# Output projection of a hybrid decoder layer: one block after another, or skewed over iterations

**Trace summary.** One profiled execution on the slowest core, in us unless ns is written; L12 is line 12 of the kernel. 1 busy time (PEld: TensorE's weight loads), 2 busy tenths in 40 slices (PEclk: granted clock), 3 DMA queues, 4 the chain that ended last, 5 costly groups with the idle time before them and its releaser, 6 DMA issues.

```text
span 2276.7 us, 31991 instructions; the slowest of 8 cores (2251.5 to 2276.7 us)
## 1 busy us (share of the span) xinstructions
PE 1368.4 (60%) x10608; PEld 811.1 (36%) x10608; DVE 1026.1 (45%) x2181; ACT 713.8 (31%) x1000; POOL 388.8 (17%) x422
## 2 busy tenths in 40 slices
PE   2374665666457668778767655555642678888400
PEld 0142332344245346446445323333321334344200
DVE  1332434444477666656555533333344122222376
ACT  1311221222135447557547421111110122222233
POOL 1000000000123323322222310000001122222231
PEclk8677776888657878888789875555565899999755
DMA  9828774667436667788778854445213785876595
GB/s 168 176 46 133 118 127 84 122 109 103 121 122 179 204 207 226 222 231 244 214 223 252 230 149 100 99 97 111 74 52 106 263 307 173 270 237 196 187 287 183
DMA packets 85269, 384.29 MB, mean 169 GB/s; under 512 B 15986, under 2 KB 28991, under 8 KB 64372
## 3 DMA queue, kind: packets, MB, share of 16 engines
q0 software_dynamic: 51744, 287.61, 51.9%
q1 hardware_dynamic: 33364, 94.65, 12.2%
HBM read 494.89 MB, written 105.42 MB: 264 GB/s over the span
## 4 chain that ended last, share of the span: by engine, by line
PE 37%; DVE 22%; DMA 20%; issue 11%; ACT 7%; SPq 1%; DVEq 1%; POOL 1%; ACTq 0%; POOLq 0%
PE pb L131 32%; DMA s_A<-wbscr,s_A 5%; PE pb L135 5%; DVE s_W L163 5%; DMA s_A<-cache_v,s_xn 5%; DMA s_A<-w_ada 4%; DVE s_W L174 3%; DVE s_A L163 3%; DVE s_W L160 2%; ACT s_sq L146 2%; ACT s_A L146 2%; ACT s_W L146 2%; DVE s_A L169 2%; DMA s_W<-h2scr,s_A 1%; DMA s_xt<-xp 1%
## 5 line engine op out<-in xcount | busy, mean ns | idle before, releaser
L131 PE MATMUL pb<-s_A,s_W 128*128 128x129 bf16 (+2 forms) x4024 | 702.8, 329 | 168.3 <-DVE s_W L163 59.2
L131 PEld LDWEIGHTS pb<-s_A,s_W 128*128 128x128 bf16 (+1 forms) x4024 | 341.5, 108 | 517.1 <-issue 357.8
L146 ACT ACTIVATE s_W<-pb,s_cst 128x1024 bf16<-128x1024 f32 (+1 forms) x288 | 302.7, 1065 | 189.0 <-PE pb L131 176.3
L135 PE MATMUL pb<-s_idb,s_W 128*128 128x128 bf16 x1668 | 147.8, 242 | 156.9 <-ACT s_A L146 69.1
L146 ACT ACTIVATE s_W<-pb 128x512 f32<-128x512 f32 (+2 forms) x195 | 116.0, 595 | 391.4 <-PE pb L131 281.8
L146 ACT ACTIVATE s_A<-pb 128x1024 bf16<-128x1024 bf16 (+3 forms) x161 | 123.3, 766 | 316.8 <-PE pb L131 271.3
L131 PE MATMUL pb<-s_W,s_A 128*128 128x256 bf16 (+2 forms) x1088 | 185.4, 310 | 50.3 <-DVE s_W L174 47.1
L131 PE MATMUL pb<-s_A 64*128 64x256 bf16 (+3 forms) x1315 | 182.1, 324 | 37.2 <-DVE s_A L160 18.0
L174 DVE CAST s_W<-s_A 128x2048 bf16<-128x2048 f32 x128 | 156.3, 1223 | 105.8 <-DMA s_A<-cache_v,s_xn 59.0
L135 PEld LDWEIGHTS pb<-s_idb,s_W 128*128 128x128 bf16 x1668 | 120.9, 110 | 182.0 <-issue 169.0
L174 DVE COPY s_W<-pb 128x258 f32<-128x258 f32 (+2 forms) x177 | 104.8, 592 | 100.8 <-PE pb L131 53.5
(11 more groups left out here) (163 smaller groups left out, 1518.8 us busy)
## 6 DMA issues: line engine op xcount, KB each, us to landing
wbscr<-w_exp POOLq DMA_DIRECT2D x64, 768.0 KB
s_xt<-xp SPq DMA_DIRECT2D x48, 512.0 KB, 4.2
yscr<-s_W SPq DMA_DIRECT2D x48, 512.0 KB, 2.9
s_A<-w_ada POOLq DMA_DIRECT2D x12, 1024.0 KB
x1scr<-s_W SPq DMA_DIRECT2D x16, 512.0 KB, 3.0
s_A<-x1scr SPq DMA_DIRECT2D x16, 512.0 KB
yp<-s_A SPq DMA_DIRECT2D x16, 512.0 KB, 3.0
s_A<-w_in POOLq DMA_DIRECT2D x8, 640.0 KB
```

What stands on the lines that cost most here:

```text
L131: return self._add('pe', 'c', lambda e: e.matmul(out, lhsT, rhs, start=start, stop=stop, **kw), [lhsT, rhs], [out])
L135: return self._add('pe', 'c', lambda e: e.transpose(out, in_, ident), [in_, ident], [out])
L146: return self._add('act', 'c', lambda e: e.activation(out, in_, func, bias=bias, scale=scale, **kw), rd, [out, accum_out])
```

**Old kernel.**

- median of 3 runs: 2290.56 us (2284.81 to 2291.38)
- the profiled execution: 2279.44 us
- its span, slowest core (core 4): 2276.7 us (cores 2251.5 to 2276.7)
- busy share of the span: PE 60%, PE weight load 36%, DVE 45%, ACT 31%, POOL 17%
- mean granted clock of PE, core 4: 0.750

**Reference program.**

```python
h = rmsnorm(x) * (1 + sc1) + sh1
z = h @ w_in                                   # q, k, v, u, vs
o = diff_attn(q, k, v, lam, rel_bias)          # two softmax maps per head, causal, T5 bias
o = rmsnorm(o, g_subln) * (1 - lam_init)
sg = u * spatial_gate(layernorm(vs), w_s, b_s)
x = x + g1 * (concat(o, sg) @ w_o)             # the stage that is changed
h = rmsnorm(x) * (1 + sc2) + sh2
x = x + g2 * hier_moe(h)                       # router: 4 + 16 logits; top-2 of 4 experts in 1 of 4 groups
y = rmsnorm(x, g_final)
```

**Patch.**

- The chunks of queries are taken from 7 down to 0. The upper halves of KT and VS are then free once chunk 4 is done. Two units later (`jlate`) the program records the eight loads of w_o (now into the upper half of KT) on POOL, and on SP the loads of two modulation rows and of x for blocks 0 and 1.
- The block's work is cut into functions, and iteration i runs parts of several blocks: the rows of block i+1, the second half of the norm of block i-1, the projection of block i, the transposes of block i-2, and at every fourth iteration the logits of four blocks.
- There are four buffers for x, two for x1, three for the norm. The multiplies by 1/rms and by the scale are one operation. Both copies of the transposes are on ACT.
- The router's matmul has the weights as the stationary operand and 512 columns of four blocks as the moving one; its result (20 x 512) is copied by DVE, transposed back by four small transposes, and added to the bias for four blocks at once.
- The twelve copies of expert weights are recorded at iterations 7 to 18, each held back by the first block's logits of a group of four: 7 to 10, 11 to 14 and 15 to 18.
- Constants of the router move to other places; the tile HL and they lie no longer where expert weights are gathered.

```diff
-            for c in range(8):
+            for c in reversed(range(8)):
                 for h in range(4):
...
+            jlate = 2 + max(j for j, un in enumerate(units) if un[0] == 4)
...
+                if j == jlate:
+                    for fc in range(8):
+                        P.dma('pool', WO[:, fc // 2, fc % 2, :], w_o[fc * 128:(fc + 1) * 128, :])
+                    for i in range(2):
+                        P.dma('sp', SH2[i], modscr[0:1, i * D:(i + 1) * D].to_broadcast([128, D]))
+                        b2_load(i)
...
-            for k in range(8):
-                P.dma('pool', WO[:, k, :], w_o[k * 128:(k + 1) * 128, :])
...
+            def b2_out(t):
...
+                for half in range(2):
+                    C = slice(half * 512, (half + 1) * 512)
+                    bk = nextbank()
+                    for fc in range(8):
+                        P.mm(bk[R, :], chunks[fc], WO[:, fc // 2, fc % 2, C], start=(fc == 0), stop=(fc == 7))
+                    P.tt('dve', tmpf[R, C], bk[R, :], Gt[R, C], ALU.mult)
+                x1, xn_ = x1b[t % 2][R, :], xnf[t % 3][R, :]
+                P.tt('dve', x1, tmpf[R, :], xbf[t % 4][R, :], ALU.add)
+                b2_load(t + 4)
+                P.dma('sp', x1scr[t * 128:t * 128 + rows, :], x1)
+                s = sscols(4)
+                P.act(sq[R, :], x1, AF.Square, accum_out=s[R, 0:1])
+                P.act(s[R, 1:2], s[R, 0:1], AF.Sqrt, bias=EPS, scale=1.0 / D)
+
+                def rest():
+                    P.recip(s[R, 2:3], s[R, 1:2])
+                    P.stt('dve', xn_, x1, s[R, 2:3], sc[R, :], ALU.mult, ALU.mult)
+                    P.tt('dve', xn_, xn_, sh[R, :], ALU.add)
+                    hb = h2b[t % 2]
+                    P.copy('act', hb[R, :], xn_)
+                    P.dma('sp', h2scr[t * 128:t * 128 + rows, :], hb[R, :])
+                return rest
...
+            def b2_logits(t):
+                if t < 16:
+                    bk = nextbank()
+                    for dk in range(8):
+                        P.mm(bk[0:20, :], wrt[:, dk, :], h2T4[:, dk, :], start=(dk == 0), stop=(dk == 7))
+                    P.copy('dve', lgT[0:20, :], bk[0:20, :])
+                    return
...
+            b2_rows(0)
+            rest = None
+            for i in range(21):
+                if i + 1 < 16:
+                    b2_rows(i + 1)
+                if rest:
+                    rest()
+                    rest = None
+                if i < 17:
+                    rest = b2_out(i)
+                if i >= 3 and (i - 3) % 4 == 3 and i - 3 < 16:
+                    b2_logits(i - 3)
+                if 0 <= i - 2 < 17:
+                    b2_turn(i - 2)
+                if i >= 4 and (i - 4) % 4 == 3 and i - 4 < 16:
+                    b2_lgturn(i - 4)
+                if i - 2 == 16:
+                    b2_logits(16)
+                if i >= 7:
+                    prepass(1, LG[:, (i - 7) // 4 * 4, :])
```

More of the change, by code:

```diff
@@ L1104, in build_program @@
             nbanks[0] = 8
-            for k in range(8):
-                P.dma('pool', WO[:, k, :], w_o[k * 128:(k + 1) * 128, :])
[L1109 to L1139, removed]
+            b2_load(2)
+            b2_load(3)
             for s_ in range(4):
@@ L1148, in build_program, with b2_rows @@
             P.dma('sp', iotab, iotab_in)
-            for t in range(16):
+            P.memset('dve', LG[:, 16, :], 0.0)
+            def b2_rows(t):
                 bk = nextbank()
@@ L1162, in build_program @@
-            b2_block(16, 32, chunks, xs, G1s)
+            def b2_out(t):
+                if t < 16:
+                    rows, Gt, sh, sc = 128, G1p, SH2[0], SH2[1]
+                    chunks = [aoT[t % 2][:, h, :] for h in range(4)] + [SGT[:, g, t * 128:(t + 1) * 128] for g in range(4)]
+                else:
+                    rows, Gt, sh, sc = 32, G1s, SH2[2], SH2[3]
+                    chunks = [SAO[:, h, :] for h in range(4)] + [SGS[:, g, :] for g in range(4)]
+                R = slice(0, rows)
+                for half in range(2):
[19 more added lines that the diff above has]
+                return rest
@@ new lines, in b2_turn @@
+            def b2_turn(t):
+                rows = 128 if t < 16 else 32
+                o = (t % 4) * 128
+                for hf in range(2):
+                    bk = nextbank()
+                    for d4 in range(4):
+                        dk = hf * 4 + d4
+                        P.tr(bk[:, d4 * 128:d4 * 128 + rows], xnf[t % 3][0:rows, dk * 128:(dk + 1) * 128], idf[0:rows, 0:rows])
+                    pcopy('act', h2T4[:, hf * 4:(hf + 1) * 4, o:o + rows],
+                          bk[:].rearrange("p (k t) -> p k t", k=4)[:, :, 0:rows])
@@ new lines, in b2_logits @@
+            def b2_logits(t):
+                if t < 16:
+                    bk = nextbank()
+                    for dk in range(8):
+                        P.mm(bk[0:20, :], wrt[:, dk, :], h2T4[:, dk, :], start=(dk == 0), stop=(dk == 7))
+                    P.copy('dve', lgT[0:20, :], bk[0:20, :])
+                    return
+                bk = nextbank()
+                for dk in range(8):
+                    P.mm(bk[0:32, 0:20], h2T4[:, dk, 0:32], wrt[:, dk, :], start=(dk == 0), stop=(dk == 7))
+                P.tt('dve', LG[0:32, 16, :], bk[0:32, 0:20], brB[0:32, :], ALU.add)
@@ new lines, in b2_lgturn @@
+            def b2_lgturn(t):
+                bk = nextbank()
+                for j in range(4):
+                    P.tr(bk[:, j * 20:(j + 1) * 20], lgT[0:20, j * 128:(j + 1) * 128], idf[0:20, 0:20])
+                P.tt('dve', LG[:, t - 3:t + 1, :], bk[:, 0:80].rearrange("p (b n) -> p b n", b=4),
+                     brB[:].rearrange("p (a n) -> p a n", a=1).to_broadcast([128, 4, 20]), ALU.add)
+            b2_rows(0)
[18 more added lines that the diff above has]
+                    prepass(1, LG[:, (i - 7) // 4 * 4, :])
```

36 lines of the change are left out of this document (19 added, 17 removed).

**Forecast.** No engine bounds the output projection: its blocks run serially. Skewed, DVE's 7.5 us loop bounds; with logits and low clock 8.3, beside bursts 9.0. Routing starts 182.1 us earlier: 2097, on the median 2108 us; range 2060 to 2162.

**Outcome.** Change in run time: -8.2%.

The changed kernel takes **2106.87 us** (median of four runs, 2085.86 to 2110.8) against 2290.25 us beside it: a ratio of 0.918 [0.9126, 0.9235]. Forecast were 2108 us and a range of 2060 to 2162. The profiled execution took 2085.86 us and is the shortest of the four, so on it the positions in time count, and the total by the median.

What follows compares the result with a forecast made beforehand.

Steps and rivals of the forecast that it cites:

- sixteen plain intervals: Output projection, block to block: DVE's loop with one ACT step, 7.5 us each, plus 0.3 for low-clock stretches.
- lumps of logits in them: Output projection: logits of four blocks on PE add 2 us per four blocks, 0.5 a block.
- x1 stores beside bursts: Output projection: x1 stores delayed behind weight copies add 0.7 us in each of nine iterations from 7.
- tail, to the routing: After block 16's x1: last norm, copies, transposes and logits take 24.0 us until the routing starts.
- The 0.3 for stretches at the low clock: Output projection: 0.3 us added per iteration for times when PE's clock is low.
- rival (a): Output projection: PE's clock stays low, 13.1 us an iteration, 2183 us in all; chance 0.10.
- the row of 15.7 us: Profile before: the v store behind expert copies took 15.7 us, used to price x1 stores beside bursts.
- rival (b): Output projection: x1 stores land behind a whole burst, nine iterations at 12.8 us, 2142 in all; chance 0.13.
- I take nothing for both together: Attention: turned chunk order gains at most 30 us, early w_o loads cost 0 to 20; net counted as nothing.
- rival (d): Attention: turned chunk order gains the full 30 us, 2078 in all; chance 0.12.
- (c): Output projection: in-order queues keep the skew from overlapping, 14.6 us an iteration, 2202 in all; chance 0.04.
- (e): Attention's last two chunks: gathers held on POOL, v gathers waited for in full, slower than before, 2308; chance 0.03.

Runs made afterwards that it cites:

- copies in attention: The changed kernel with its twelve weight copies moved into attention, one after each 8 units, none in the output projection stage: 2084.9 us, ratio 0.9134.
- late w_o alone: The changed kernel with w_o, the modulation rows and x of blocks 0 and 1 loaded after attention: 2119.08 us.
- The serial loop: The changed kernel without the skew, each block finished before the next, all else kept: 2232.52 us, ratio 0.9743.
- The run with small pieces: The changed kernel with each weight copy of the stage cut into six transfers of a sixth of the columns: 2178.45 us, ratio 0.9537.
- the two runs with four buffers: The changed kernel with four buffers for x1 and h2, not two: 2109.74 us; the same with the norm's second half after the next block's add: 2097.57 us.

**Why the prediction was right.**

The median was right within 1.1 us, and so were the mechanism and the sign. That it came so close is luck. Some steps were too dear and one too cheap, and they cancelled in part: on the profiled execution the forecast was 2097 us and the time 2085.86. What brings the medians within 1.1 us is chance: that execution lies 21 us under its median, the one before 11 under its own. On the profiled core:

| step | forecast | measured |
|---|---|---|
| attention's last scaling ready | 1343.7 | 1329.0 |
| from there to block 0's x1 | 10.6 | 8.2 |
| sixteen plain intervals | 16 x 7.5 + 4.8 | 16 x 7.2 |
| lumps of logits in them | 8.0 | 4.0 |
| x1 stores beside bursts | 6.3 | 28.7 |
| tail, to the routing | 24.0 | 17.7 |
| routing begins | 1517.4 | 1503.9 |
| first gather to the end | 532.7 | 536.6 |

**The loop.** It bounds as forecast, on DVE with one step on ACT, at 7.2 and not 7.5 us. The terms that the prediction lists for it add up to 7.8, not 7.5; of them the two gate multiplies with their gaps were too dear, 1.86 us for the 1.52 from 1364.49 to the add at 1366.01. The 0.3 for stretches at the low clock was not needed. The lump of logits was sized well: without bursts (copies in attention) the three intervals that hold it are 2.1, 3.5 and 3.2 us above 7.2, 8.8 in all for the 8.0 forecast. In the change only the first shows (11.2), as the others lie under waits for stores.

**The clock** rose to 0.89, and rival (a) fell. PE does pause, 35.0 us in twelve waits for ACT, yet these left 0.92 in the stretch of the bursts. From 1422 to 1464 us it was 1.00, with waits of PE for ACT of 2.10, 1.99 and 3.46 us in it. Longer pauses did bring the low level: it was 0.50 from 1416.8 to 1420 us, behind a wait of 10.84 us for ACT, and 0.69 in the tail, with a wait of 7.06 us. The Trainium skill tells in "TensorE: Matmul & The Clock Gate", section "A second HAM failure mode: psum-queue depth-cycling", of short pauses between groups, so frequent that the clock went to and fro. Here the short ones did not do that.

**The stores: the step that failed.** The prediction said that by the row of 15.7 us "it just fits in two iterations (16.6), and I add 0.7 for the nine iterations from 7". The copies' own cost was right: 48.6% of 100 us from 1386 to 1486 on their queue, for eight copies and part of the last four, is at most 6.1 us each, for 6.0. But a store beside a burst landed in up to 28.2 us, not 15.7, and three intervals are 14.5, 15.6 and 20.2, together 28.7 us above 7.2. That is rival (b)'s mechanism: 14.5 + 15.6 = 30.1 us for two iterations that hold a whole burst and the add, where (b) had 25.5. It did not hold for nine iterations, because bursts start 43 us apart and last about 25, and the loop runs at its plain pace between them. So the term was 22 us too small, and (b) as priced (34 us over the forecast) too large. The rule cited from the Trainium skill, "DMA: Bandwidth & Descriptors", section "Queues, rings and completion order", turns between queues packet by packet, would have had the store land in about 6 us. The landings of the two that DVE waited for longest were 28.2 and 25.1. The row of 15.7 was thin ground: it has one landing, of a store beside copies in pairs, not in fours. The turns themselves were right, and their reading as equal shares of the time was wrong. The DMA queues show it from 1400 to 1422 us, when the first burst moves beside SP's transfers (packets, MB, share of 16 engines):

```profile
q0 software_dynamic: 160, 2.75, 89.7%
q1 hardware_dynamic: 158, 0.40, 7.1%
```

The packets go one for one, 160 of the copies (first line) to 158 of SP's; in time, each batch of some 16 rows of the copies stands beside 14 to 32 rows of SP's. But 112 of the 160 are rows of 24 KB, 0.897 x 22 x 16 / 112 = 2.8 us of an engine each (the other 48 are writes of 4 bytes), and a packet of SP's takes 0.071 x 22 x 16 / 158 = 0.16 us. A burst has 4 x 32 such rows, 8 per engine, and a store of x1 has 128 packets of 4 KB, 8 per engine as well. So while a burst lasts SP's queue moves little more than one such store. From 1400 to 1422 us these were the last 52 packets of the store before and 90 of h2's, issued earlier; the store issued at 1400.64 moved behind them, once the copies were through. In the second burst it is the same: from 1445 to 1464 us all the rows on SP's queue are h2's, of 2 KB, and the store issued at 1445.46 moves after that. The packets that moved took no longer than elsewhere (0.17 us at 4 KB, against 0.16 without copies), so it is the turns that make a store late, and not a memory that the burst holds.

**Attention and start.** "I take nothing for both together" was wrong by 14.7 us on this core, half of rival (d)'s 30. Its gain came by the reason given, fewer waits for v gathers. Its cost, "0 to 20 us" for w_o's loads, didn't show: six of the eight go out in one go on POOL, the other two after waits of 2.79 and 5.06 us, and PE's wait of 9.28 us is gone. That late w_o alone, in the turned order, starts the stage 12 us later fits.

**The tail** took 17.7 us: the sixteen f32 instructions took 8.91 and not 13, since the clock came up after the first six.

**Rivals (c) and (e).** The serial loop is slower than (c) had it, 16.4 us a block and 2232.52 in all against 14.6 and 2202: its clock was 0.69 over the stage, where (c) counted PE at the high one. Of (e) there is no trace: waits for v gathers shrank.

The sum of these is -14.7 - 2.4 - 9.6 - 4.0 + 22.4 - 6.3 = -14.6, and +1.1 for what small differences leave in the intervals; the routing came 13.5 us before the forecast and the stage after it took 3.9 more. That 3.9 lies within what that stage varies without any edit.

What stays open is what exactly SP's long issues waited for. The run with small pieces could not show the turns, as it had no burst left; the packets of the change's own trace show them.

**What to carry to other kernels.**

A loop whose engines each wait for the one before is worth skewing before any one operation is made cheaper: the skew gave 138 of the stage's 180 us and the clock with it, and what made single steps cheaper (the grouped router) then showed nothing. After it, ask which buffer is freed by a transfer, and price that transfer with the largest burst beside it, not alone, and by packets: here a queue of short ones got one turn for each long one of the other. Where it waits, move the burst; here more buffers only handed the wait to the queue. And moved bytes are paid where they go, here with 15 us of attention for 21 us of the stage.

**What the runs showed of the hardware that was not expected.**

Two stores of 512 KB on SP's queue, 3.0 us alone, landed after 28.2 and 25.1 us beside four copies of 768 KB on POOL's queue, at a DMA share of 0.91. The engines took from both queues packet for packet, 160 to 158 in 22 us, though the copies' rows took 2.8 us each and SP's packets 0.16. With more such transfers outstanding, in the two runs with four buffers, the instruction on SP that issues the next took 8.78, 18.54, 16.13 and 18.17 us instead of 0.3 to 0.5, and held all that stands behind it. And the granted clock was 1.00 over 42 us with waits of PE of up to 3.46 us in them, and 0.50 right behind one of 10.84 us.
